# Refills of the second experts issued by ScalarE, masks and router weights behind the first inputs, two small products and fewer half transfers in an encoder layer with 32 experts

## The chip, the cores and the metric

The kernel runs on one core of a Trainium2 chip. The metric is the device time of one execution in microseconds. It is a single program in Bass with a written-out instruction list for each engine: TensorE (PE), VectorE (DVE), ScalarE (ACT), GpSimd (POOL) and SyncE (SP), which order themselves with semaphores.

## What is computed

One encoder layer on x of 256 tokens by 1024 channels, all in float32:

```python
n = rmsnorm(x, norm1_w)
proj = n @ w_in                       # 1024 x 3584, seven column blocks of 512
a = hgrn2(q, forget_f, forget_b, v, gate)      # gated linear recurrence, both directions
b = conformer_conv(cv * sigmoid(cg))           # depthwise conv of 31 taps, LayerNorm, swish
h = x + concat(a, b) @ w_out
n2 = rmsnorm(h, norm2_w)
logits = n2 @ router_w + router_b              # 32 experts, the best 4 of each token
for each expert e, its tokens xb:
    hdn = xb @ w1[e] + b1[e]                   # 1024 -> 2048
    act = min(glu, 7) * sigmoid(1.702 * min(glu, 7)) * (clip(lin, -7, 7) + 1)
    y = act @ w2[e] + b2[e]                    # 1024 -> 1024
h = h + gate * y summed over the experts of a token
out = rmsnorm(h, final_norm_w)
```

The weights of an expert are 12 MiB, those of all 32 are 402.7 MB.

## The kernel before

**The front.** SP loads x, a few constants and then w_in, in seven column blocks in the order CV, CG, FF, FB, QZ, IV, GZ, each in two halves of 1 MiB (positions 0 to 13 of the ring; CV is positions 0 and 1, CG 2 and 3), and w_out in four. PE projects block by block. The CV and CG parts are made in turn; for the first two parts of CV it does the lower halves first. VectorE makes the convolution tap by tap (L691), then q, then the levels of the recurrence in turn with PE. ScalarE issues five loads of its own after its fourth part of nT (L439 to L443): the rest of the constants, the masks, the router weights, the router bias and the weights of the second norm. VectorE waits for three of these before it begins the convolution and multiplies the router weights by the norm weights (L747). The masks are loaded into a piece of the ring which before that is scratch of ScalarE's row sums.

**Routing.** After the output projection PE turns rows of h into columns, makes the logits, and issues two products of 512 columns that nobody reads (`keep_clock`, L1305). VectorE chooses the experts, PE ranks the tokens (L1336 to L1342) and gathers the tokens of the first two experts in quarters (L1379).

**The experts.** They are taken in pairs n = 0 to 15, each with up to 64 tokens: expert 2n in columns 0 to 63 and expert 2n+1 in columns 64 to 127 of the array. A pair has 8 up-steps and 4 down-steps. A step multiplies with one 1 MiB slot of either expert (L1421) and counts `s_mm` up by one. The order is the up-steps of pair n, then the down-steps of pair n-1. The ring has 18 slots of 1 MiB, taken two at a time as 9 doubles. A *unit* j is a double: 2 MiB of one expert, for two steps in a row. Units 2m (k = 0, the first expert) and 2m+1 (k = 1, the second) serve the same two steps. There are 192. The first nine are loaded as the front sets ring slots free. Each later one takes the slots of unit j-9, and may be issued when the step that last reads them is done:

```python
def released(j, side):
    return HALF * ((j - DOUBLES) // 2) + (HALF if side is None else side + 1)
```

So units 2m+1 and 2m+2 are freed by the same steps. Units in `IN_HALVES` are issued as two transfers of 1 MiB with a release and a semaphore each (rows of 8 KB), the others as one of 2 MiB (rows of 16 KB). Halves are the units 9 to 35 and the last 24. SP issues all of them in the order of their release (L361 whole, L365 halves), the last half in two pieces (L370), and then the weights of the final norm (L374).

**ScalarE in the experts' part.** Ahead of its loop over the pairs it copies the four quarters of the first pair's tokens (L573) and the first pair's gates (`gates_copy(0, 0)`, L564; PE makes them after up-step 2, L1391). In the loop it copies the next pair's tokens (L557, behind up-steps 4 and 5) and gates, evacuates the up-products (L531, L537), makes two sigmoids (L550) and evacuates the down-products of the pair before (L543). The final products are combined at L1468 and added to h at L991.

Of the kernel before, what the change touches and what calls it, by code (L numbers as in the profile page):

```python
# [30 lines left out]
ALU = mybir.AluOpType  # L31
# [3 lines left out]
P = 128  # L35
T = 256
NT = T // P
# [59 lines left out]
FIRST = [3, 4, 5, 0, 6, 7, 8, 1, 2]  # L97
FINAL = FIRST[len(UNITS) % DOUBLES]
X_RING = [s for s in FIRST if s != FINAL][:X_DOUBLES]
IN_HALVES = set(range(DOUBLES, 4 * DOUBLES)) | set(range(len(UNITS) - 24, len(UNITS)))  # L100


def released(j, side):
# [19 lines left out]
def encoder_layer(nc, x, w_in, w_out, w1, w2, prm, dww, b1, b2, router_w, router_b,  # L123
# [17 lines left out]
    with keep:  # L141
# [146 lines left out]
        def unit_slot(j, side):  # L288

            return HALF * FIRST[j % DOUBLES] + side  # L290
# [18 lines left out]
        def small(k):  # L309

            return ps[:, (6, 7, 5)[k % 3], 0:T].rearrange("p (a j) -> p a j", j=SUB)

        block = keep.enter_context(nc.Block())


        @block.sync
        def _(sp):
# [6 lines left out]
            def load_front(pos, src):  # L324
                part = slice(4 * (pos % 2), 4 * (pos % 2) + 4)
                sp.dma_start(ring[:, pos % F_SLOTS].rearrange("p (c n) -> p c n", c=4), src[:, part, :])\
                  .then_inc(full[pos % F_SLOTS], 16)

            for i, col in enumerate(W_IN_COLUMNS):
                for pos in (2 * i, 2 * i + 1):  # L330
                    if pos >= F_SLOTS:
                        sp.wait_ge(proj, (pos - F_SLOTS) // 2 + 1)
                    load_front(pos, w_in_v[:, :, col * CW:(col + 1) * CW])
            for i in range(2):
                for pos in (2 * (N_IN + i), 2 * (N_IN + i) + 1):
                    sp.wait_ge(proj, (pos - F_SLOTS) // 2 + 1)
                    load_front(pos, w_out_v[:, :, i * CW:(i + 1) * CW])

            def weight(e, kind, c):

                view = (w1_v, w2_v)[kind]
                return view[e, c] if isinstance(e, int) else view[bass.ds(e, 1), c].rearrange("e p n -> p (e n)")

            for j, side in transfers()[:-1]:
                n, kind, c, k = UNITS[j]
                slot = unit_slot(j, side or 0)
                if j >= DOUBLES:
                    sp.wait_ge(s_mm, released(j, side))
                elif slot < 2 * N_IN - F_SLOTS:
                    sp.wait_ge(proj, N_IN)  # L350
                elif slot < 2 * N_FRONT - F_SLOTS:
                    sp.wait_ge(hprod, H * (3, 5)[slot // 2 - 1])
                elif slot < F_SLOTS:
                    sp.wait_ge(proj, slot // 2 + 1)
# [61 lines left out]
        def _(act):  # L416
# [18 lines left out]
            for c in range(C // 2):  # L435
                act.wait_ge(xT_ok, c // 2 + 1)
                a.activation(nT[:, c, :], ps[:, 4 + c // 2, (c % 2) * T:(c % 2 + 1) * T], ACT.Copy, scale=n1w[:, c:c + 1])\
                 .then_inc(nT_act, 1)
            act.dma_start(cst[:, K_IOTA:K_END], consts[:, K_IOTA:K_END]).then_inc(r_in, 16)  # L439
            act.dma_start(msk_f, masks).then_inc(m_in, 16)  # L440
            act.dma_start(rw[:], router_w.rearrange("(c p) e -> p c e", p=P)).then_inc(r_in, 16)
            act.dma_start(rb[:], router_b.partition_broadcast(P)).then_inc(r_in, 16)
            act.dma_start(nrow[:], norm2_w.partition_broadcast(P)).then_inc(w2r_in, 16)  # L443

            act.wait_ge(sc_ok, 1)
            a.activation(lbs[:, 2:4], lbs[:, 0:2], ACT.Exp).then_inc(sc_ok, 1)
# [78 lines left out]
            def evacuate_glu(n):  # L525
                act.wait_ge(s_mm, done(n, UP, C - 1))
                if isinstance(n, int) and n == 0:
                    act.wait_ge(tabled, 1)
                else:
                    act.wait_ge(s_tg, 2 * n)  # L530
                a.activation(hid[:, 0, :], pair(0), ACT.Copy).then_inc(s_evg, 1)  # L531
# [20 lines left out]
            def x_copy(n, buf, hf):  # L552
                act.wait_ge(s_xps, 2 * n + hf + 1)
                if isinstance(n, int) and n >= 2:
                    act.wait_ge(s_mm, done(n - 2, UP, C - 1))
                src = ps[:, 7, :].rearrange("p (c s) -> p c s", c=4)
                a.activation(xg[:, buf, 4 * hf:4 * hf + 4], src, ACT.Copy)\  # L557
                 .then_inc(s_x, 1)

            def gates_copy(n, buf):  # L560
                act.wait_ge(s_gps, n + 1)
                if isinstance(n, int) and n >= 3:
                    act.wait_ge(s_comb, PIECES * (n - 2))
                a.activation(gsel[:, buf], ps[:, 7, 0:NT * P].rearrange("p (i t) -> p i t", i=NT), ACT.Copy)\  # L564
                 .then_inc(s_gt, 1)
# [17 lines left out]
            a.activation(gT, ps[0:E, 4, 0:T], ACT.Copy).then_inc(gT_sb, 1)  # L583
            x_copy_first(3)
            gates_copy(0, 0)
            for n in range(PAIRS):
                if n + 1 < PAIRS:
                    for hf in (0, 1):
                        x_copy(n + 1, (n + 1) % 2, hf)
                    gates_copy(n + 1, (n + 1) % 3)  # L590
                evacuate_glu(n)
                evacuate_linear(n)
                for hf in (0, 1):
                    sigmoid(n, hf)
                if n > 0:
                    evacuate_out(n - 1)
            act.wait_ge(tabled, 1)
            n_more = act.value_load(nextra[0:1, 0:1], min_val=0, max_val=EXTRA)
            act.wait_ge(s_comb, PIECES * (PAIRS - 1))
# [35 lines left out]
        def _(dve):  # L635
# [106 lines left out]
                                  msk[:, BASE:BASE + 1, :].to_broadcast([P, H * NT, P]),  # L742
                                  pair(2).rearrange("p (a t) -> p a t", t=P)).then_inc(lev, 1)

            dve.wait_ge(r_in, 48)
            for c in range(C):
                last = w.tensor_scalar(rw[:, c, :], rw[:, c, :], n2w[:, c:c + 1], None, ALU.mult)  # L747
            last.then_inc(rw_ok, 1)
            dve.wait_ge(fills, 6)
            conv_input(0)  # L750
            conv_input(1)
# [6 lines left out]
            conv(2, 6, 26)  # L758
            forget(1)
            conv(2, 26, TAPS)  # L760
            dve.wait_ge(ev_act, QZ + 1)
            w.tensor_tensor(q[:], heads(pair(QZ % 2)), sA, ALU.mult).then_inc(ev_dve, 1)
            dve.wait_ge(ev_dve, 1)
# [306 lines left out]
        def _(pe):  # L1070
# [229 lines left out]
                              start=(c == 0), stop=(c == C - 1))  # L1300
                return last

            def keep_clock():

                mm(ps[:, 5, :], ident, cst[:, 0:512], start=True, stop=True)  # L1305

            for order in range(6):
                head_out(order)
# [18 lines left out]
                head_out(order)  # L1327
            logits(1, 1, 0)
            rows_to_columns(1, 1, 1)
            logits(1, 1, 1).then_inc(lgt_ps, 1)  # L1330
            keep_clock()
            keep_clock()

            pe.wait_ge(sel_ok, 1)
            s = rt[:, 7]
# [285 lines left out]
```

## Time and profile before

| | |
|---|---|
| time, median of 3 runs | 1111.97 us (1109.78 to 1113.19) |
| the profiled execution | 1111.73 us, span 1109.8 us |
| PE, DVE, ACT busy | 1047.2, 315.6, 138.1 us |
| HBM read | 425.01 MB |
| mean granted TensorE clock | 0.982 |

A profile is one execution. PE, DVE, ACT and POOL are the busy times of the engines, PEld the weight loads beside the matmuls. Matmul ends are modelled, so that a busy PE is not PE at its peak. In the rows below, SPq and ACTq are the sequencers of SP and ScalarE, at which transfers are issued. A DMA share is the mean busy share of the core's 16 DMA engines. A matmul in float32 stands as more than one record.

### The profile page before, as it was taken

To read this page: it belongs to the slowest core of one execution; us is meant where nothing else is said; L and a number is where in the kernel's file an instruction comes from. 1 tells how busy PE (TensorE), PEld (TensorE's weight loads), DVE (VectorE), ACT (ScalarE), POOL (GpSimd) and SP (SyncE) were. 2 spreads that over 40 slices of the span, in tenths; PEclk is the share of its full clock that TensorE was granted. 3 is DMA by queue.
4 is the path that set the end of the run, shared out by engine and by line. 5 is a ranking of instruction groups with operands and counts; after the bars stand their busy time and mean duration, and the time that the engine had idled before them with its cause. 6 is when DMAs were issued, how large, how long until landed. Compare 5 with 4: busy or idle time off the path is not lost.

```text
span 1109.8 us, 13153 instructions
## 1 busy us (share of the span) xinstructions
PE 1047.2 (94%) x5578; PEld 470.8 (42%) x5578; DVE 315.6 (28%) x723; ACT 138.1 (12%) x212; POOL 2.8 (0%) x12
## 2 busy tenths in 40 slices
PE   8999999999999999989899999898998989989987
PEld 7885755443434343434343333333343424333332
DVE  1987563232222212122221212030202121221223
ACT  3012212101010101100101010101010101101012
POOL 1000000000000000000000000000000000000000
PEclk9999999999999999989999999999999999989999
DMA  9942366999999999999999999999999999999993
GB/s 343 355 152 106 154 250 262 415 418 420 421 427 428 428 427 427 429 426 427 429 425 429 428 428 428 428 427 427 428 428 428 426 428 430 423 422 421 421 420 149
DMA packets 47916, 426.95 MB, mean 385 GB/s; under 512 B 5604, under 2 KB 6032, under 8 KB 16880
## 3 DMA queue, kind: packets, MB, share of 16 engines
q1 hardware_dynamic: 46096, 424.32, 91.5%
q10 hardware_dynamic: 1760, 1.75, 0.5%
q8 instruction: 47, 0.77, 0.3%
q14 instruction: 13, 0.11, 0.0%
HBM read 425.01 MB, written 1.05 MB: 384 GB/s over the span
## 4 chain that ended last, share of the span: by engine, by line
PE 69%; DMA 28%; DVE 1%; issue 1%; ACT 1%; SPq 0%; DVEq 0%
PE ps L1421 43%; DMA ring<-in_w 27%; PE ps L1363 5%; PE ps L1117 5%; PE ps L1468 4%; PE ps L1102 2%; DMA ring<-in_w_in 1%; PE ps L1113 1%; PE ps L1201 1%; PE ps L1450 1%; PE ps L1217 1%; PE ps L1440 1%; PE ps L1160 1%; PE ps L1391 1%; PE ps L1379 1%
## 5 line engine op out<-in xcount | busy, mean ns | idle before, releaser
L1421 PE MATMUL ps<-ring,xg 128*64 128x512 f32 x2096 | 480.9, 601 | 17.2 <-DMA ring<-in_w 10.0
L1421 PEld LDWEIGHTS ps<-ring,xg 128*64 128x64 f32 x2096 | 144.3, 137 | 287.9 <-issue 280.1
L1421 PE MATMUL ps<-ring,aT 128*64 128x512 f32 x960 | 227.4, 622 | 29.0 <-issue 27.6
L952 DVE TENSOR_TENSOR glu<-ps,b1T 128x256 f32<-128x256 f32 x64 | 24.2, 420 | 435.7 <-PE ps L1440 435.7
L1421 PEld LDWEIGHTS ps<-ring,aT 128*64 128x64 f32 x960 | 75.1, 142 | 157.3 <-issue 155.0
L991 DVE TENSOR_TENSOR h<-h,ps 128x512 f32<-128x512 f32 x64 | 44.0, 688 | 235.0 <-PE ps L1468 235.0
L557 ACT ACTIVATE xg<-ps 128x512 f32<-128x512 f32 x30 | 17.9, 597 | 426.0 <-PE ps L1363 426.0
L1468 PE MATMUL ps<-y,gsel 128*128 128x512 f32 x128 | 70.7, 640 | 0.0
L1363 PEld LDWEIGHTS ps<-sel,n 128*128 128x128 f32 x480 | 55.8, 191 | 24.3 <-issue 24.3
L1363 PE MATMUL ps<-sel,n 128*128 128x128 f32 x480 | 61.5, 281 | 0.0
L1117 PE MATMUL ps<-nT,ring 128*128 128x256 f32 x256 | 56.6, 381 | 0.0
L1117 PEld LDWEIGHTS ps<-nT,ring 128*128 128x128 f32 x256 | 48.2, 190 | 6.5
L691 DVE SCALAR_TENSOR_TENSOR ring<-ring,dwT 128x256 f32<-128x256 f32 x120 | 47.8, 475 | 0.0
L550 ACT ACTIVATE sig<-glu 128x512 f32<-128x512 f32 x32 | 20.1, 630 | 202.9 <-DVE glu L963 202.9
L1468 PEld LDWEIGHTS ps<-y,gsel 128*128 128x128 f32 x128 | 19.4, 188 | 50.4 <-issue 50.4
L1102 PE MATMUL ps<-nT,ring 128*128 128x256 f32 x128 | 28.0, 380 | 2.6 <-DMA ring<-in_w_in 2.6
L1440 PEld LDWEIGHTS ps<-cst,hid 128*128 128x128 f32 x128 | 16.7, 195 | 26.3 <-issue 26.3
L1102 PEld LDWEIGHTS ps<-nT,ring 128*128 128x128 f32 x128 | 24.2, 190 | 6.2 <-issue 3.0
L531 ACT ACTIVATE hid<-ps 128x1024 f32<-128x1024 f32 x16 | 16.4, 1023 | 83.3 <-PE ps L1421 83.3
L952 DVE TENSOR_TENSOR lin<-ps,b1T 128x256 f32<-128x256 f32 x64 | 24.0, 416 | 8.1 <-PE ps L1450 8.1
L1450 PEld LDWEIGHTS ps<-cst,hid 128*128 128x128 f32 x128 | 18.8, 189 | 16.7 <-issue 16.7
L1440 PE MATMUL ps<-cst,hid 128*128 128x128 f32 x128 | 22.8, 300 | 0.0
(205 smaller groups left out, 480.5 us busy)
## 6 DMA issues: line engine op xcount, KB each, us to landing
ring<-in_w SPq DMA_DIRECT2D x141, 2048.0 KB, 30.9
ring<-in_w SPq DMA_DIRECT2D x101, 1024.0 KB, 17.5
ring<-in_w_in SPq DMA_DIRECT2D x14, 1024.0 KB, 15.8
ring<-in_w_out SPq DMA_DIRECT2D x4, 1024.0 KB, 9.2
h<-in_x SPq DMA_DIRECT2D x2, 512.0 KB, 4.1
ring<-in_w SPq DMA_DIRECT2D x2, 512.0 KB, 24.7
nrow<-in_norm_w ACTq DMA_DIRECT2D x1, 512.0 KB, 13.7
ring<-in_final_w SPq DMA_DIRECT2D x1, 512.0 KB, 21.1
```

The lines of the kernel that those rows point to most:

```text
L550: a.activation(sig[:, part], glu[:, part], ACT.Sigmoid, scale=ALPHA).then_inc(s_sig, 1)
L557: a.activation(xg[:, buf, 4 * hf:4 * hf + 4], src, ACT.Copy)\
L691: ins = w.scalar_tensor_tensor(out=acc[:, c, :], in0=u[:, c, tap:tap + T], scalar=wt, in1=acc[:, c, :], op0=ALU.mult, op1=ALU.add)
L952: last = w.tensor_tensor(dst[:, :, at], src[:, :, at], b1T[:, part, bass.ds(es[k], 1)].to_broadcast([P, 4, BLK]), ALU.add)
L991: w.tensor_tensor(h[:, t, cols], h[:, t, cols], ps[:, bank, :], ALU.add).then_inc(s_sum, 1)
L1102: last = mm(ps[:, order, 0:T], ring[:, 2 * i + k // 4, (k % 4) * CW + c * P:(k % 4) * CW + (c + 1) * P], nT[:, k, :], start=(k == 0), stop ...
L1117: last = mm(ps[:, base + part // 2, o:o + T], wt[c][:, part * P:(part + 1) * P], nT[:, c, :], start=(c == 0), stop=(c == C - 1))
L1363: last = mm(ps[:, 7, c * P:(c + 1) * P], n2[:, t, d:d + P], sel[:, t, :], start=(t == 0), stop=(t == NT - 1))
L1421: last = mm(ps[at, bank, :], x[:, chunk, at], ring[:, slot, part * CW:(part + 1) * CW], start=(chunk == 0), stop=(chunk == C - 1))
L1440: last = tr(ps[:, 6, c * P:(c + 1) * P], chunk_of(hid[:, GLU], 4 * hf + c), ident)
L1450: last = tr(ps[:, 6, c * P:(c + 1) * P], chunk_of(hid[:, LIN], 4 * hf + c), ident)
L1468: mm(ps[:, bank, :], gsel[:, buf, t, :], y[:, half * CW:(half + 1) * CW], start=True, stop=True)\
```

## The change

Four edits:
- The five loads that ScalarE issued are issued by SP: the masks after the two halves of CG, behind a wait for both row sums; the rest of the constants, the router weights and bias after FF; the second norm's weights after FB. VectorE scales the router weights after the convolution instead of ahead of it.
- Of the units from 9 on, those with k = 1 are issued by ScalarE, each behind a wait for the count of its release, at places written into its loop over the pairs. Its sigmoids move in among them. The last half of unit 191 stays with SP.
- `keep_clock` gets a size; one product of 128 columns is added ahead of the last part of the second logits, and one of 256 after the two of 512.
- Only the last 8 units come in halves at the end, not the last 24.

```diff
-IN_HALVES = set(range(DOUBLES, 4 * DOUBLES)) | set(range(len(UNITS) - 24, len(UNITS)))
+IN_HALVES = set(range(DOUBLES, 4 * DOUBLES)) | set(range(len(UNITS) - 8, len(UNITS)))
...
+                if i == CG:
+                    sp.wait_ge(rms1, NT)
+                    sp.dma_start(msk_f, masks).then_inc(m_in, 16)
+                if i == FF:
+                    sp.dma_start(cst[:, K_IOTA:K_END], consts[:, K_IOTA:K_END]).then_inc(r_in, 16)
+                    sp.dma_start(rw[:], router_w.rearrange("(c p) e -> p c e", p=P)).then_inc(r_in, 16)
+                    sp.dma_start(rb[:], router_b.partition_broadcast(P)).then_inc(r_in, 16)
+                if i == FB:
+                    sp.dma_start(nrow[:], norm2_w.partition_broadcast(P)).then_inc(w2r_in, 16)
...
                 slot = unit_slot(j, side or 0)
+                if j >= DOUBLES and k == 1:
+                    continue
...
             x_copy_first(3)
             gates_copy(0, 0)
+            def refill(n, kind, c):
+                count = done(n, kind, c)
+                for j, side in transfers()[:-1]:
+                    if j >= DOUBLES and UNITS[j][3] == 1 and released(j, side) == count:
+                        ...
+                        act.wait_ge(s_mm, count)
+                        (one dma_start, whole or half)
+
             for n in range(PAIRS):
+                for c in range(4):
+                    refill(n, UP, c)
+                    if n == 1 and c < 2:
+                        sigmoid(0, c)
+                for hf in (0, 1):
+                    refill(n, UP, 4 + hf)
+                    if n + 1 < PAIRS:
+                        x_copy(n + 1, (n + 1) % 2, hf)
+                refill(n, UP, 6)
                 if n + 1 < PAIRS:
-                    for hf in (0, 1):
-                        x_copy(n + 1, (n + 1) % 2, hf)
                     gates_copy(n + 1, (n + 1) % 3)
+                refill(n, UP, 7)
                 evacuate_glu(n)
                 evacuate_linear(n)
-                for hf in (0, 1):
-                    sigmoid(n, hf)
-                if n > 0:
-                    evacuate_out(n - 1)
+                if n == 0:
+                    continue
+                for c in range(STEPS[DOWN]):
+                    refill(n - 1, DOWN, c)
+                    if c - (n + 1 < PAIRS) in (0, 1):
+                        sigmoid(n, c - (n + 1 < PAIRS))
+                evacuate_out(n - 1)
...
             rows_to_columns(1, 1, 1)
+            keep_clock(P)
             logits(1, 1, 1).then_inc(lgt_ps, 1)
             keep_clock()
             keep_clock()
+            keep_clock(T)
```

## Rows read from the trace of the kernel before

**Rows 1.** The page: busy time and share, and 40 equal slices of the span.
```profile
PE 1047.2 (94%) x5578; PEld 470.8 (42%) x5578; DVE 315.6 (28%) x723; ACT 138.1 (12%) x212; POOL 2.8 (0%) x12
...
DMA  9942366999999999999999999999999999999993
```

**Rows 2.** Windows: busy us of each engine (instructions), granted clock, DMA share, GB/s.
```profile
205.00:300.00 95.00, 94.67 (x446) 36.64 (x442) 23.53 (x56) 11.86 (x16) 0.00 (x0) 1.00 1.01 420
300.00:420.00 120.00, 120.00 (x572) 46.47 (x572) 23.54 (x56) 14.52 (x20) 0.00 (x0) 1.00 1.01 427
1000.00:1080.00 80.00, 73.57 (x330) 26.25 (x328) 16.04 (x34) 9.37 (x12) 0.00 (x0) 1.00 1.01 421
```

**Rows 3.** The chain that ended last: start us, us, what.
```profile
41.28 41.44 PE ps L1117 x192
...
529.30 29.60 DMA ring<-in_w
...
1052.68 27.29 DMA ring<-in_w
...
1094.75 3.46 PE ps L1542 x16
```

**Rows 4.** Timeline of the front: start us, us, engine, line, what [idle before <-releaser].
```profile
6.92 0.29 ACT L431 ACTIVATE ssum<-ssum,eps 128x1 f32<-128x1 f32 x1
...
10.65 7.07 PE L1102 MATMUL ps<-nT,ring 128*128 128x256 f32 x32
...
10.84 0.44 ACTq L440 DMA_DIRECT2D ring<-in_masks  x1
...
20.33 19.88 PE L1102 MATMUL ps<-nT,ring 128*128 128x256 f32 x91 [2.60 <-DMA ring<-in_w_in]
...
26.66 1.26 DVE L747 TENSOR_SCALAR rw<-rw,prmT 128x32 f32<-128x32 f32 x8 [8.46 <-DMA rb<-in_router_b]
...
83.88 1.22 DVE L762 TENSOR_TENSOR q<-ps,cat 128x1024 f32<-128x1024 f32 x1 [4.61 <-ACT cat L478]
```

**Rows 5.** Windows of the front, columns as in rows 2.
```profile
10.00:16.00 6.00, 6.00 (x33) 5.38 (x32) 2.01 (x7) 1.41 (x5) 0.00 (x0) 1.00 1.06 389
...
30.00:40.00 10.00, 10.00 (x48) 8.81 (x47) 10.00 (x27) 1.15 (x3) 0.00 (x0) 1.00 1.05 386
```

**Rows 6.** Timeline of the routing, PE.
```profile
173.44 0.41 PE L1336 MATMUL ps<-rt,cst 128*128 128x32 f32 x2 [0.79 <-DVE rt L879]
...
174.58 0.68 PE L1341 MATMUL ps<-cst 128*128 128x256 f32 x2
...
175.86 3.68 PE L1379 MATMUL ps<-sel,n 128*128 128x128 f32 x16 [0.17 <-DVE sel L937]
...
183.05 1.16 PE L1379 MATMUL ps<-sel,n 128*128 128x128 f32 x8
```

**Rows 7.** Window of the first gather, columns as in rows 2.
```profile
176.00:178.00 2.00, 2.00 (x10) 2.00 (x11) 1.62 (x8) 0.03 (x1) 0.00 (x0) 0.50 0.02 4
```

**Rows 8.** Timeline of the first refills: SP's queue and ScalarE.
```profile
183.16 0.81 SPq L365 DMA_DIRECT2D ring<-in_w  x2
...
188.06 0.80 SPq L365 DMA_DIRECT2D ring<-in_w  x2
...
193.09 0.38 ACT L564 ACTIVATE gsel<-ps 128x256 f32<-128x256 f32 x1 [3.51 <-PE ps L1391]
```

**Rows 9.** Window of the first refills, columns as in rows 2.
```profile
188.00:194.00 6.00, 6.00 (x34) 2.62 (x34) 0.83 (x4) 0.77 (x2) 0.00 (x0) 1.00 1.01 423
```

**Rows 10.** The last half's two pieces: issue ns min/median/max, first and last start.
```profile
L370 SPq DMA_DIRECT2D ring<-in_w x2: 2134/3218/4303, 1066.0 to 1068.2; - x2
...
DMA to landing us min/median/max: 24.2/24.7/25.1
```

**Rows 11.** Issues and landings: queue, count, KB each, median us to landing.
```profile
ring<-in_w_in SPq DMA_DIRECT2D x14, 1024.0 KB, 15.8
...
ring<-in_masks ACTq DMA_DIRECT2D x1, 448.0 KB, 8.7
```

More of the change, by code:

```diff
@@ L311, in small, with weight @@
             return ps[:, (6, 7, 5)[k % 3], 0:T].rearrange("p (a j) -> p a j", j=SUB)
+        def weight(e, kind, c):
+            view = (w1_v, w2_v)[kind]
+            return view[e, c] if isinstance(e, int) else view[bass.ds(e, 1), c].rearrange("e p n -> p (e n)")
         block = keep.enter_context(nc.Block())
@@ L337, in _ @@
                     load_front(pos, w_out_v[:, :, i * CW:(i + 1) * CW])
-            def weight(e, kind, c):
-                view = (w1_v, w2_v)[kind]
-                return view[e, c] if isinstance(e, int) else view[bass.ds(e, 1), c].rearrange("e p n -> p (e n)")
             for j, side in transfers()[:-1]:
@@ L438, in _ @@
                  .then_inc(nT_act, 1)
[L439 to L443, printed above, removed]
             act.wait_ge(sc_ok, 1)
@@ L585, in _ @@
             gates_copy(0, 0)
-            for n in range(PAIRS):
+            def refill(n, kind, c):
+                count = done(n, kind, c)
+                for j, side in transfers()[:-1]:
+                    if j >= DOUBLES and UNITS[j][3] == 1 and released(j, side) == count:
+                        slot = unit_slot(j, side or 0)
+                        m, kind_in, c_in_unit, k = UNITS[j]
+                        act.wait_ge(s_mm, count)
+                        if side is None:
+                            act.dma_start(ring[:, slot:slot + HALF].rearrange("p s n -> p (s n)"),
+                                          weight(2 * m + k, kind_in, c_in_unit)).then_inc(full[slot], 16)
+                        else:
+                            cols = slice(side * 4 * CW, (side + 1) * 4 * CW)
+                            act.dma_start(ring[:, slot], weight(2 * m + k, kind_in, c_in_unit)[:, cols])\
+                               .then_inc(full[slot], 16)
+            for n in range(PAIRS):
+                for c in range(4):
[7 more added lines that the diff above has]
+                refill(n, UP, 6)
                 if n + 1 < PAIRS:
-                    for hf in (0, 1):
-                        x_copy(n + 1, (n + 1) % 2, hf)
                     gates_copy(n + 1, (n + 1) % 3)
+                refill(n, UP, 7)
                 evacuate_glu(n)
                 evacuate_linear(n)
-                for hf in (0, 1):
-                    sigmoid(n, hf)
-                if n > 0:
-                    evacuate_out(n - 1)
+                if n == 0:
[5 more added lines that the diff above has]
+                evacuate_out(n - 1)
             act.wait_ge(tabled, 1)
@@ L743, in merge_base @@
                                   pair(2).rearrange("p (a t) -> p a t", t=P)).then_inc(lev, 1)
[L745 to L748, printed above, removed]
             dve.wait_ge(fills, 6)
@@ L760, in _ @@
             conv(2, 26, TAPS)
+            dve.wait_ge(r_in, 48)
+            for c in range(C):
+                last = w.tensor_scalar(rw[:, c, :], rw[:, c, :], n2w[:, c:c + 1], None, ALU.mult)
+            last.then_inc(rw_ok, 1)
             dve.wait_ge(ev_act, QZ + 1)
@@ L1301, in logits, with keep_clock @@
                 return last
-            def keep_clock():
-                mm(ps[:, 5, :], ident, cst[:, 0:512], start=True, stop=True)
+            def keep_clock(n=512):
+                mm(ps[:, 5, 0:n], ident, cst[:, 0:n], start=True, stop=True)
             for order in range(6):
```

## The prediction

> **What bounds the kernel now.** I read the page's shares and slices first [rows 1]. The reader is to see that from the eighth slice on the DMA engines are full in every slice, while PE, 94% busy too, is busy by a modelled end. The windows by stage separate the two [rows 2]: from 205 us to 1080 us the DMA share is 1.01, and the rate has two levels, 420 to 421 GB/s where refills come in halves (205 to 300, 1000 to 1080) and 427 GB/s where they come whole. PE is busy 100% up to 420 us and 92% in the last of them, where the DMA has no gap. The chain of waits [rows 3] says the same: from 529 us on it has ten pieces of 26 to 34 us of "DMA ring<-in_w", and the last of them ends at 1052.68 + 27.29 = 1079.97 us. From there PE runs through to 1094.75 + 3.46 = 1098.2, and the final norm and store follow. So three things can move the end: when the stream of refills starts, its rate, and how much of the stream lies behind the last transfer for which PE waits. A 1 MiB half takes 1.049 MB / 421 GB/s = 2.49 us, a whole unit 2.097 / 427 = 4.91 us.
>
> The profiled execution has a span of 1109.8 us and took 1111.73 us, so 1.9 us lie outside; it is 0.2 us under the median of the three runs, 1111.97. A measurement can tell about 0.3%, 3.3 us, from no change.
>
> **Masks and router weights behind the first inputs.** Before, ScalarE issues five loads, the masks at 10.84 us, together 224 + 448 + 128 + 16 + 512 KB = 1.36 MB, while the first four input halves are under way; PE ends the parts that it can do at 17.72 (10.65 + 7.07) and waits until 20.33 for the next weights, 2.6 us [rows 3, 4]. Afterwards the masks go behind position 3 in SP's own queue (the second half of column block CG, for which PE waits) and the rest behind positions 5 and 7. At 386 to 389 GB/s [rows 5] most of the 1.36 MB goes from in front of position 3; x, the small constants and four halves are 5.4 MB, and the stall needs only 1.0 MB (2.6 us) less to vanish. The chain is PE without a break from 20.33 to 41.28 + 41.44 = 82.7 us [rows 3, 4], and what follows hangs on it, so everything moves up: -2.6 us (bounds -2.6 and 0). SP's new wait for both row sums ends at about 7.2 us (6.92 + 0.29, ScalarE's root of the second one) [rows 4]; even at 389 GB/s at most 2.8 of the 5.4 MB have gone by then, so nothing starves. Behind it in SP's queue stand the third column block, needed by PE only at 41 us, and later ones. VectorE's scaling of the router weights (1.26 us) moves behind the convolution: VectorE had waited 8.46 us for the loads, until 26.66, and now starts the convolution as soon as its input is there, and it idled 4.61 us before q at 83.88 [rows 4]. So it costs nothing; without that cover it would be 1.3 us.
>
> **Two small products.** PE idles 0.79 us before 173.44, and the 16 matmul records of the first gather then take 3.68 us; eight later ones take 1.16 [rows 6]. The granted clock was 0.50 in 176 to 178 us, the 1.2 GHz level, against 1.00 later [rows 2, 7]. The new 256-column product is L1341's again, 0.68 us of overlapping records, and fits into the idle 0.79; the 128-column one, half of that, lies where PE waits for VectorE's copy of the last columns of h. They cost nothing while those gaps last, and 1.0 us otherwise. If the clock stays at 2.4 GHz the gather gives back 3.68 - 2.2 = 1.5 us. Bounds -1.5 and +1.0; little idle is left, but before 20.33 PE idled 2.6 us and the clock reads 1.00 behind it [rows 4, 5], so idle alone does not decide. I take -1.5, a little better than even.
>
> **Fewer halves.** 16 units, 33.6 MB, come whole instead of in halves: 33.6/421 - 33.6/427 = 1.1 us less DMA [rows 2]. Near the end the fifteenth pair's up-steps must wait for both halves; the four down-steps that follow are 2 x 2.49 = 4.98 us of DMA each, more than PE needs for one (a step 3.6 us and a transposition), and take the lag up. -1.1 us (bounds -1.2 and +1).
>
> **Second experts' refills through ScalarE: the start.** A refill in ScalarE's program stands behind everything ahead of it. The first stands behind the fourth quarter's copy and `gates_copy(0, 0)`, which runs at 193.09 to 193.47. SP issued two halves at the end of each step, at 183.16, 188.06 and so on [rows 8]. Of each pair one is k = 1. After the change SP still sends one half at 183.2 and one at 188.1, ScalarE its three only from 193.5. The engines, which had no gap from 188 to 194 [rows 9], have 2.49 us of work for each 4.9 us: two halves, 2 x 2.49 = 5.0 us, are not moved. The stream is full from there to its end, so they are missing at the end: +5.0 us (bounds +4, where the fuller queues close small gaps that the engines had while each step freed just what they could move, and +5.4).
>
> Later ScalarE is on time: each of its waits in a pair (copies of x behind steps 4 and 5, gates behind 6, evacuations behind 7, sigmoids behind down-steps) ends before the next count for which a refill waits. 109 refills at 0.4 us are 44 us of an engine that is 12% busy [rows 1]; an evacuation starts 0.4 us later, with two down-steps before its result is transposed. An issue is that short with little outstanding (two took 0.81 us) [rows 8], and 2.1 to 4.3 us where SP had some ten halves outstanding [rows 10]; each queue now holds about half as many. If ScalarE did block, x copies and evacuations would be late by up to that.
>
> **The order in which refills land.** A step needs unit 2m (k = 0) and 2m+1 (k = 1), and the release frees 2m+1 together with 2m+2. In one queue 2m+1 lands first. In two that share the engines it lands no sooner than 2m+2, and since SP alone was served for two halves at the start and the two queues then get equal work, SP's stream stays ahead by one unit more. In the middle this only moves PE later against a stream that is full anyway. At the end it counts. Now the step at 1080 has five halves behind it (190 first, 189 second, 190 second, both of 191), 5 x 2.49 = 12.4 us, which fits the last landing at 1068.2 + 24.2 = 1092.4 [rows 10]. Afterwards SP's are all down when 189's first half lands, and two of ScalarE's are behind it, 5.0 us. PE still has its 1098.2 - 1080.0 = 18.2 us of steps to do from that landing, so the end moves by 12.4 - 5.0: +7.5 us (three halves of 2.49). Bounds: 0 if the engines serve transfers in the order of issue; +2.5 if SP is ahead by one half only; +8.7 if the 0.5 MB of final weights go ahead too. That the queues share is what the row of the masks shows: issued at 10.84 behind several MB of SP's, they landed in 8.7 us, where SP's own took a median of 15.8 [rows 11]; that is nearest to sharing, so I take +7.5. The Trainium skill ("DMA: Bandwidth & Descriptors", section "Queues, rings and completion order") says that each engine goes round the queues that have work, a packet at a time. By that rule the term is 7.5, by order of issue 0; the landing of the masks agrees with the rule.
>
> **Sum:** -2.6 - 1.5 - 1.1 + 5.0 + 7.5 = +7.3 us, on 1111.7: 1119.0 us.
>
> **Rivals.** (a) The likeliest, as summed, 0.50: 1115.5 to 1123. (b) Landing order hardly matters (term 0 to 2.5): the sum is -0.2 to +2.3, 1111.5 to 1114, no change that can be told; 0.20. For it: the last halves landed 24 to 25 us after their issue [rows 10], and a memory of the order of issue could lie in so long a queue. (c) Faster: two queues hide a cost per row. From 8 KB to 16 KB rows the rate goes from 421 to 427; a row's fixed part is what remains, 16 x 8192 B/421 GB/s = 311 ns, 16 x 16384/427 = 614 ns, so 303 ns for 8 KB more, 8.7 ns fixed, and without that 433 GB/s. Over 895 us of stream this is up to 12 us less, 1107; from 432 GB/s on (7.3 + 3.3 = 10.6 us less) the kernel is faster by over 0.3%. Against it: from 10 to 16 us, with both queues at work, the rate was 389, and with SP's alone 386. Also faster, without any rate: the ordering term and the late start both fail, -5.2 us, 1106.5. Together 0.20. The Trainium skill, same page, section "Issuing engines are not separate DMA queues", says that transfers of all issuing engines share the 16 DMA engines and that a second queue saves only issue time; rows 5 agree. (d) The two streams disturb each other, or ScalarE's issue blocks: 1% of 895 us is 9 us more, 1128; 0.10.
>
> **How the numbers follow.** Slower by over 0.3% (above 1115.3): 0.50 + 0.10 = 0.60, faster 0.20, same 0.20. The range of (a) is 1115.5 to 1123; 8 in 10 takes in (b) and the nearer half of (c): 1106 to 1124.
>
> **What would show it.** PE contiguous from 10.65 past 20 us; first step at about 175.4 instead of 179.5 if the clock stays up, the gather in about 2.2 us; ScalarE's first refill right behind its gates copy, about 10 us behind SP's, and two DMA holes of 2 to 3 us in between; near the end the wait of pair 15's first down-step at about 1087, with about 5 us of DMA behind it. Wrong if the rate in the whole-unit stage is 430 or more, if the landings of k = 1 are not behind those of k = 0, or if holes at the start are made up.

## The result: 0.23% slower, and the profile after

The changed kernel took 1113.62 us (median of 20 runs, 1111.3 to 1117.1), the kernel before 1111.15 us (median of 20, 1109.21 to 1113.19). The ratio is 1.0023, 95% interval 1.0015 to 1.003: slower by 2.5 us, under the 0.3% bound and far from the forecast of 7.3 us. The profiled execution took 1114.55 us with a span of 1112.6, which is 2.8 us over that of the kernel before; the two can be compared step by step.

The page of the changed kernel: busy time, DMA share of 40 slices, the two queues (packets, MB, share; q1 is SP's, q10 ScalarE's), and issues with their median us to landing. It answers to [rows 1] and [rows 11].

```profile
PE 1045.0 (94%) x5582; PEld 471.5 (42%) x5582; DVE 315.9 (28%) x723; ACT 138.3 (12%) x212; POOL 2.8 (0%) x12
DMA  9943356999999999999999999999999999999992
q1 hardware_dynamic: 29712, 233.78, 50.8%
q10 hardware_dynamic: 15840, 192.29, 40.9%
...
ring<-in_w SPq DMA_DIRECT2D x83, 2048.0 KB, 17.9
ring<-in_w ACTq DMA_DIRECT2D x74, 2048.0 KB, 30.7
ring<-in_w ACTq DMA_DIRECT2D x35, 1024.0 KB, 21.2
ring<-in_w SPq DMA_DIRECT2D x34, 1024.0 KB, 13.2
```

The last column is what to look at: a whole unit that SP issues lands 18 us after its issue, one that ScalarE issues 31 us after it, though each queue carries 60 units in the stage of whole units (350 to 940 us).

The timeline of the changed kernel in the front, the routing and the first refills (start us, us, engine, line, what, idle before), for [rows 4], [rows 6] and [rows 8]:

```profile
7.34 1.50 SPq L341 DMA_DIRECT2D ring<-in_masks  x1
10.69 19.53 PE L1135 MATMUL ps<-nT,ring 128*128 128x256 f32 x88
...
170.74 0.41 PE L1371 MATMUL ps<-rt,cst 128*128 128x32 f32 x2 [0.37 <-DVE rt L912]
...
173.16 2.05 PE L1414 MATMUL ps<-sel,n 128*128 128x128 f32 x16 [0.17 <-DVE sel L970]
...
178.84 33.54 SPq L376 DMA_DIRECT2D ring<-in_w  x8
...
188.76 0.38 ACT L570 ACTIVATE gsel<-ps 128x256 f32<-128x256 f32 x1 [3.51 <-PE ps L1426]
188.77 8.56 ACTq L605 DMA_DIRECT2D ring<-in_w  x5
```

PE runs from 10.69 us without the wait at 20.33; the gather takes 2.05 us; the first release is at 178.84 instead of 183.16, 4.3 us sooner. ScalarE's first refill is issued at 188.77, right behind its gates copy and 9.9 us behind SP's.

Windows of the changed kernel, columns as in [rows 2], for [rows 2], [rows 5] and [rows 9]:

```profile
10.00:16.00 6.00, 6.00 (x33) 5.38 (x32) 2.72 (x11) 2.78 (x6) 0.00 (x0) 1.00 1.05 388
178.00:184.00 6.00, 6.00 (x33) 2.52 (x30) 0.00 (x0) 0.64 (x2) 0.00 (x0) 1.00 0.50 175
184.00:188.00 4.00, 4.00 (x23) 1.64 (x22) 0.00 (x0) 0.38 (x1) 0.00 (x0) 1.00 0.70 262
188.00:194.00 6.00, 6.00 (x32) 2.56 (x32) 2.50 (x10) 0.38 (x1) 0.00 (x0) 1.00 0.77 291
...
178.00:200.00 22.00, 22.00 (x118) 9.79 (x116) 6.63 (x23) 2.00 (x5) 0.00 (x0) 1.00 0.75 291
200.00:295.00 95.00, 94.21 (x444) 36.73 (x442) 23.54 (x56) 11.86 (x16) 0.00 (x0) 1.00 1.01 421
295.00:420.00 125.00, 118.88 (x554) 46.46 (x552) 23.55 (x56) 12.58 (x18) 0.00 (x0) 0.99 1.01 427
```

The holes at the start are there. The 22 us from the first release on carried 22 x 291 = 6.40 MB; the kernel before carried 384 GB/s x 22 = 8.45 MB in its own (183 to 205 us, the row below). As one window begins 0.84 us ahead of the release and the other 0.16, 0.68 us at 427 GB/s or 0.29 MB is an artefact, and 1.76 MB, 4.1 us, were not moved. Later the rates are 421 and 427 GB/s, those of [rows 2]: two queues are no faster than one.

```profile
183.00:205.00 22.00, 22.00 (x120) 10.01 (x120) 6.62 (x23) 2.00 (x5) 0.00 (x0) 1.00 0.95 384
```

The chain of the changed kernel at its end, for [rows 3]:

```profile
953.65 29.66 DMA ring<-in_w
983.45 3.65 PE ps L1456 x16
...
1032.42 3.65 PE ps L1456 x16
...
1083.24 3.65 PE ps L1456 x16
...
1097.89 3.46 PE ps L1577 x16
```

The last piece that the profile calls DMA ends at 983.3 us; that of [rows 3] ended at 1079.97. From 1032.42 us on PE runs without a gap to the last four down-steps at 1083.24 (0.68 us idle in front of them). So the time is made up thus (profiled executions): the last ring half landed at 1066.3 + 24.0 = 1090.3 us (before 1092.4, [rows 10]), 2.1 us sooner, and from there to the end of the last step it was 11.1 us (before 5.8), 5.3 us more. -2.1 + 5.3 = +3.2, and the last step ended at 1097.89 + 3.46 = 1101.35 instead of 1098.2.

```profile
L381 SPq DMA_DIRECT2D ring<-in_w x2: 379/426/472, 1065.8 to 1066.3; - x2
...
DMA to landing us min/median/max: 23.1/23.6/24.0
```

### The profile page after: what moved, and what is told of

It reads as the page before. It is cut to its first block, busy times and chain, and to the rows that moved or that the text cites. A ratio compares the mean times of both kernels' runs of the same rounds, so it can differ in the third digit from the quotient of the medians.

```text
span 1112.6 us, 13145 instructions
## 1 busy us (share of the span) xinstructions
PE 1045.0 (94%) x5582; PEld 471.5 (42%) x5582; DVE 315.9 (28%) x723; ACT 138.3 (12%) x212; POOL 2.8 (0%) x12
## 3 DMA queue, kind: packets, MB, share of 16 engines
q1 hardware_dynamic: 29712, 233.78, 50.8%
## 4 chain that ended last, share of the span: by engine, by line
PE 64%; DMA 32%; DVE 1%; issue 1%; ACT 1%; DVEq 0%; ACTq 0%; POOL 0%; POOLq 0%
PE ps L1456 38%; DMA ring<-in_w 32%; PE ps L1398 5%; PE ps L1150 5%; PE ps L1503 3%; PE ps L1135 3%; PE ps L1146 1%; PE ps L1234 1%; PE ps L1485 1%; PE ps L1250 1%; PE ps L1193 1%; PE ps L1426 1%; PE ps L1109 1%; PE ps L1475 0%; PE ps L1414 0%
## 6 DMA issues: line engine op xcount, KB each, us to landing
ring<-in_w SPq DMA_DIRECT2D x2, 512.0 KB, 23.6
```

## The experiments

Three questions: what is each part worth by itself; why do ScalarE's refills land so much later than SP's; and why does that, with the late start, cost 6 us and not 12.5. "Before" beside them took 1111.43 us (E1 to E4), 1111.52 (E5 to E8) and 1111.72 (E9 to E12). Ratios are to it, with 95% intervals. The times are medians; each view is of one profiled execution.

### One part at a time

**E1, the front alone** (label e1_front_only). Before, with only this part of the change:

```diff
+                if i == CG:
+                    sp.wait_ge(rms1, NT)
+                    sp.dma_start(msk_f, masks).then_inc(m_in, 16)
...
-            act.dma_start(msk_f, masks).then_inc(m_in, 16)
```

> The kernel before with only the masks, constants, router weights and norm weights moved into SP's queue (and the scaling of the router weights behind the convolution). Theory of the prediction: PE does not wait at 20.33 us, the first up-step comes 2.6 us earlier, and since the stream of refills is full from there to its end, the whole 2.6 us arrive: ratio 0.9977. Rival: the front moves, but the stream's end does not follow by as much, because the engines have small gaps near the start of the stream in any case: half of it or less, ratio 0.999 or above.

1107.43 us, ratio 0.997 (0.9957 to 0.9983). The stall is 0.77 us where it was 2.60, and in this execution the gather ran at full clock too (2.05 us from 173.88).

**E2, the two products alone** (label e2_clock_only).

```diff
+            keep_clock(P)
             logits(1, 1, 1).then_inc(lgt_ps, 1)
...
+            keep_clock(T)
```

> The kernel before with only the two small products. Theory of the prediction: the clock stays at its 2.4 GHz level through the first gather, whose 16 records take about 2.1 instead of 3.7 us, and 1.5 to 1.6 us arrive at the end: ratio 0.9986. Rival: the clock stayed up in the changed kernel only because the front had moved; here the gather is slow in at least one of the executions and the time is unchanged, ratio 1.000.

1110.03 us, ratio 0.9986 (0.9975 to 0.9998), about 1.5 us less. Gather 2.05 us, and the idle before the ranks 0.36 us.

**E3, fewer halves alone** (label e3_halves_only).

```diff
-... | set(range(len(UNITS) - 24, len(UNITS)))
+... | set(range(len(UNITS) - 8, len(UNITS)))
```

> The kernel before with only 8 instead of 24 halves at the end. Theory of the prediction: 33.6 MB go at 427 instead of 421 GB/s, 1.1 us less, ratio 0.999. Rival: the coarser grain makes the fifteenth pair's steps late by up to 2.5 us and this is not taken up before the end, ratio 1.001 to 1.002.

1111.94 us, ratio 1.0005 (0.999 to 1.002): nothing. PE waits 4.83 us at once for a whole unit, and then runs through to the last down-steps, whose first waits for ScalarE. The timeline of E3:

```profile
1053.44 9.65 PE L1421 MATMUL ps<-ring,xg 128*64 128x512 f32 x32 [4.83 <-DMA ring<-in_w]
...
1080.53 3.66 PE L1421 MATMUL ps<-ring,xg 128*64 128x512 f32 x16 [0.68 <-ACT y L543]
```

The last row is the step at 1080.10 of the kernel before, which waited there for a transfer. In E3 it waits for `y`, ScalarE's evacuation of the fifteenth pair's product: its weights are there already. The stream ends sooner (the last ring half landed at 1090.7 us against 1092.4), but PE does not.

E3 also speaks on the clock. It has no new product, its idle time before the ranks is 0.79 us as in [rows 6], and yet its gather took 2.05 us:

```profile
174.75 0.41 PE L1336 MATMUL ps<-rt,cst 128*128 128x32 f32 x2 [0.79 <-DVE rt L879]
...
177.17 2.05 PE L1379 MATMUL ps<-sel,n 128*128 128x128 f32 x16 [0.17 <-DVE sel L937]
```

E4, with an idle time of 0.80, took 3.68. In E1 the granted clock was 0.50 from 169 to 171 us and 1.00 again at the gather. So without the products the gather is slow in some executions and not in others, and the gain of E2 is an average over them.

**E4, ScalarE's refills alone** (label e4_scalar_only): before, with the two loops that issue refills as in the change, and 24 units in halves at the end.

```diff
+                if j >= DOUBLES and k == 1:
+                    continue
...
+                refill(n, UP, 6)
```

> The kernel before with only the second experts' refills issued by ScalarE. The changed kernel is 2.5 us slower; if the three other edits bring 2.6 + 1.6 + 1.1 = 5.3 us, this edit costs 7.8: 4.1 us of stream lost at the start (1.7 MB less moved in the first 22 us of refills by the windows of the changed kernel) and the rest by the order of landing. Ratio 1.007. Rival: the order costs nothing by itself and the others bring less than their traces say: then this one costs the 4.1 us of the start only, ratio 1.0037.

1116.39 us, ratio 1.0044 (1.0026 to 1.0062): +4.9 us. **E5, the change without them** (label e5_without_scalar), that is E1, E2 and E3 together:

> The changed kernel with all refills back in SP's queue: the front, the small products and the 8 halves only. The edits measured alone gave -0.30%, -0.14% and +0.05%. If they add: ratio 0.996, 1107. Rival (the three do not add, since the order in which the last steps get their weights hides part of them): 0.998 or above.

1107.82 us, ratio 0.9968 (0.9954 to 0.9982). Beside the change's 1.0023, ScalarE's refills cost 0.55 points, 6.1 us. This part is the whole loss; all else gains 3.6 us. The prediction had 12.5 for this part and 5.2 for the rest (4.1 without the halves).

### Why ScalarE's transfers land later

In the stage of whole units the lag is 12.5 us (views of the issue lines, from 350 to 940 us, in the changed kernel: issue ns, first and last start, then landing):

```profile
L601 ACTq DMA_DIRECT2D ring<-in_w x60: 361/362/365, 355.1 to 933.5; - x60
...
DMA to landing us min/median/max: 26.7/30.7/33.4
```

```profile
L372 SPq DMA_DIRECT2D ring<-in_w x60: 327/328/331, 355.1 to 933.5; - x60
...
DMA to landing us min/median/max: 15.3/18.2/20.7
```

Also read from them: ScalarE never blocks, an issue takes it 0.36 us. The prediction put the lag down to SP's head start at the start. A rival is that the hardware favours one of the queues, another that the late first issue is all of it. E6 exchanges the queues, E7 takes the head start away.

**E6, first experts to ScalarE** (label e6_first_to_scalar).

```diff
-                if j >= DOUBLES and k == 1:
+                if j >= DOUBLES and k == 0:
...
-... UNITS[j][3] == 1 and released(j, side) == count:
+... UNITS[j][3] == 0 and released(j, side) == count:
```

> The changed kernel with the roles of the queues exchanged: ScalarE issues the refills of k = 0, SP those of k = 1. The loss at the start stays as it is (ScalarE is as late, 1.7 MB or 4.1 us). What changes is which stream lags. Theory (order of landing): now the late stream is the one that the release frees for the pair after, so unit 2m+1 no longer waits behind 2m+2; the lag of what a step needs shrinks by two units, and of the 5.7 us that the changed kernel lost between the last landing and the last step most comes back: ratio 0.999 against the kernel before, the changed kernel has 1.0023. Median landing times of k = 0 longer than of k = 1, and no wait of PE for DMA before about 400 us. Rival (order does not matter, only ScalarE's lateness does): same time as the changed kernel, 1.002.

1110.68 us, ratio 0.9999 (0.9991 to 1.0008). ScalarE's median is 33.3 us and SP's 30.4 in the whole-unit stage: exchanged, the gap is 2.9 us instead of 12.5, so ScalarE's queue as such is not the slower one by 12.5. The time is 2.7 us under the changed kernel's by the ratios, with intervals that do not meet, and there is still no gain over one queue.

**E7, the start by SP** (label e7_start_by_sp): SP sends the second experts' refills too, up to the third step.

```diff
-                if j >= DOUBLES and k == 1:
+                if j >= DOUBLES and k == 1 and released(j, side) > 3:
...
+... and released(j, side) > 3 and released(j, side) == count:
```

> The changed kernel with the three halves of k = 1 that are free before ScalarE has copied the first gates (counts 1 to 3) issued by SP. Theory: the holes of the DMA between 179 and 190 us vanish, 4.1 us; and SP's stream has no head start of one unit, so the lag in order is one unit instead of two and the end gives back another 2 to 3 us: ratio 0.9965 or so. Rival (the start is made up somewhere anyway): 1.001 to 1.002.

1112.96 us, ratio 1.0013 (1.0003 to 1.0022). The holes are smaller: 359 GB/s over the 22 us, against 291.

```profile
178.00:200.00 22.00, 22.00 (x120) 9.81 (x118) 6.63 (x23) 2.00 (x5) 0.00 (x0) 1.00 0.92 359
```

It gained 1.1 us by the ratios, with intervals that overlap. And the head start explains the lag only while refills are halves: from 192 to 300 us both queues' medians are 11.9 us, the gap is gone; yet from 350 us on they are 19.7 and 30.5. It opens at about 300 us, where the units turn from halves to whole ones. The packets show how. Queues of E7 between 310 and 330 us (packets, MB, share), when SP's queue was at whole units (16 KB rows) and ScalarE's still had halves (8 KB rows) in it:

```profile
q1 hardware_dynamic: 404, 5.38, 63.4%
q10 hardware_dynamic: 404, 3.14, 37.6%
```

The same number of packets from either queue, and 1.7 times the bytes from SP's. So the queues get equal numbers of rows, and the one that is first at the longer rows gets more bytes until the other is there too; the lead stays from then on, as equal rows bring equal bytes. The changed kernel shows the same between 302 and 322 us:

```profile
q1 hardware_dynamic: 479, 5.02, 59.6%
q10 hardware_dynamic: 478, 3.45, 41.4%
```

There a gap was open before: the halves issued from 260 to 290 us landed like this.

```profile
ring<-in_w SPq DMA_DIRECT2D x6, 1024.0 KB, 17.2
ring<-in_w ACTq DMA_DIRECT2D x6, 1024.0 KB, 24.3
```

So of the changed kernel's 12.5 us, 7.1 are from the start, and the passage from halves to whole units adds 5.4. E6 has the mirror image. Its gap is 6.3 us at that place (17.3 and 23.6), but there ScalarE's queue is first at the whole units, and from 310 to 330 us it gets more bytes for as many packets; the gap shrinks to the 2.9 us:

```profile
q10 hardware_dynamic: 431, 4.66, 55.2%
q1 hardware_dynamic: 435, 3.90, 46.4%
```

The Trainium skill ("DMA: Bandwidth & Descriptors", section "Queues, rings and completion order") says that an engine goes round the queues that have work, a packet each turn; its packet is a group of descriptors. The 404 and 404 records, which the profile calls packets and which are rows here, agree with equal turns; how many rows make a turn no run here shows. The Trainium skill, same page, section "Issuing engines are not separate DMA queues", says that issuing from several engines saves only the time of the issue. The 421 and 427 GB/s, with one queue and with two, agree.

**E10, whole units from the start** (label e10_whole_from_start) tests this: E7 without the passage from halves to whole units.

```diff
-IN_HALVES = set(range(DOUBLES, 4 * DOUBLES)) | set(range(len(UNITS) - 8, len(UNITS)))
+IN_HALVES = set(range(len(UNITS) - 8, len(UNITS)))
```

> As e7 (the first refills of k = 1 by SP), but units 9 to 35 come whole, so that no queue passes from 8 KB rows to 16 KB rows in the middle. In e7 the two queues' landings were within 1 us of each other until 300 us (median 17.2 and 17.6 from issue) and 11 us apart behind the change of size (17.4 to 20 against 29 to 31). Theory (the engines take one row from each queue in turn, so the queue that comes to 16 KB rows first gets twice the bytes while the other still has 8 KB rows): with one size the gap between the queues' medians stays under 3 us to the end of the whole units, PE's step that e7 begins at 981 us comes 5 to 8 us earlier against its stream. Rival (SP is favoured in the steady state whatever the rows): the gap is 10 us or more again. The time itself: the first refill is freed one step later, 4.9 us in which nothing is moved, and 27 units save some 2 us: about that of e7 or 1 to 4 us less.

The gap is gone for the whole stage, and from 302 to 322 us packets and bytes are equal (views of E10 as above):

```profile
L601 ACTq DMA_DIRECT2D ring<-in_w x61: 361/362/363, 349.8 to 937.7; - x61
...
DMA to landing us min/median/max: 25.8/30.3/33.1
```

```profile
L372 SPq DMA_DIRECT2D ring<-in_w x61: 327/328/328, 349.8 to 937.7; - x61
...
DMA to landing us min/median/max: 25.6/30.2/32.9
```

```profile
q1 hardware_dynamic: 294, 4.29, 50.5%
q10 hardware_dynamic: 293, 4.28, 50.3%
```

So no queue is favoured, and the gap of E7 comes from the passage. The time is 1110.49 us, ratio 0.9995 (0.9983 to 1.0006), 2 us below E7 (the intervals just overlap), though a whole unit is released later and the 22 us of the start carried only 283 GB/s. The passage back shows the mechanism the other way round. In E4 the medians of SP and ScalarE are 18.7 and 31.2 us at 900 to 930 us, and for halves 24.8 and 26.7 at 960 to 990, 34.6 and 34.8 at 1020 to 1070: there SP's queue is first at the short rows, and ScalarE's catches up.

### Why a lag of 12.5 us and a late start cost only 6

**E8, the end by SP** (label e8_end_by_sp): ScalarE's refills end at unit 143.

```diff
-                if j >= DOUBLES and k == 1:
+                if j >= DOUBLES and k == 1 and j < 144:
```

> The changed kernel with units from 144 on (the last four pairs' worth, 48 units) all issued by SP in the order of release, as before the change. The start is as in the changed kernel, 4.1 us lost. Theory: the lag by order is a matter of the last ring only; ScalarE's backlog is served within 30 us, the order is then that of release, and the 5.7 us come back: ratio 0.998. Rival (the lag that PE has picked up by then stays): 1.002.

1111.47 us, ratio 0.9994 (0.9979 to 1.0009). **E9, E7 and E8 together** (label e9_start_and_end_by_sp):

> The changed kernel with both repairs: the first three halves of k = 1 and all units from 144 on by SP. e7 alone moved the last landing by some 2.5 us but the end by only 0.8 to 1.1, because the last twelve steps ran at PE's own pace; e8 alone gave 3.2 us. Theory: with the order repaired at the end the stream decides again, so the start's loss shows in full: 1.0023 less 0.3% (e8) less 0.2 to 0.35%, ratio 0.996 to 0.9975, as without ScalarE's queue (0.9968). Rival (the start's loss never counts): 0.9994, as e8.

1109.4 us, ratio 0.998 (0.9969 to 0.9991). By the ratios the order at the end costs 3.2 us (change against E8) or 2.7 (change against E6), the start 1.1 (change against E7) to 1.6 (E8 against E9); 3.2 and 1.6 make 4.8, and 1.3 us are left to E5. The intervals overlap in the two comparisons for the start and in that of E9 with E5. The prediction had 7.5 and 5.0.

Where the 7.5 went is seen at the last transfers. The first of the last four down-steps needs the first half of unit 189, and the prediction had two halves behind it, 5.0 us. In the changed kernel ScalarE issued it at 1055.6 us:

```profile
L605 ACTq DMA_DIRECT2D ring<-in_w x1: 361/361/361, 1055.6 to 1055.6; - x1
...
DMA to landing us min/median/max: 25.3/25.3/25.3
```

It landed at 1080.9 us. SP's first half of unit 190, freed by the same step, was issued at 1055.5 and took 24.9 us, to 1080.4. So SP was no longer ahead, and four halves were still to come (the second ones of 189 and 190 and both of 191), up to 1090.3. The issues from 1000 us on say the same; the median us to landing is in the last column:

```profile
ring<-in_w SPq DMA_DIRECT2D x8, 1024.0 KB, 24.8
ring<-in_w ACTq DMA_DIRECT2D x7, 1024.0 KB, 25.4
```

SP's queue is the first to come back to short rows, so its lead goes the way it came; E4's medians above show the same. The same count in the other runs (E11 and E12 are described below; us of one profiled execution each):

| run | 189's first half lands | last ring half lands | between | the step begins | and waits for |
|---|---|---|---|---|---|
| before | 1080.0 | 1092.4 | 12.4 | 1080.10 | the transfer |
| E11, one queue | 1078.0 | 1090.4 | 12.4 | 1078.11 | the transfer |
| E5, one queue | 1075.3 | 1087.9 | 12.6 | 1076.63 | `y` |
| E4, two queues | 1088.4 | 1097.8 | 9.4 | 1088.62 | the transfer |
| E12, two queues | 1081.8 | 1091.4 | 9.6 | 1081.88 | the transfer |
| change, two queues | 1080.9 | 1090.3 | 9.4 | 1083.24 | `y` |
| E6, queues exchanged | 1077.8 | 1090.4 | 12.6 | 1077.88 | the transfer |
| E10, two queues, whole units from the start | 1078.2 | 1090.6 | 12.4 | 1078.39 | the transfer |

E4's execution was the slowest of its seven, 3.4 us over their median.

In E4, E12 and the change about 3 us less of the stream lie behind that transfer, one half and not three. With the queues exchanged, so that the half which the step needs is SP's, nothing is lost, and neither is in E10, where the queues were level ahead of the passage back and SP's then fell behind (33.0 us to landing against 28.2). That is the order term: 3 us.

The last ring half, counted from the first release, landed at 911.5 us in the change and 908.6 in E5 (2.8 us later, before rounding), at 912.6 in E12 and 909.0 in E11 (3.6 later). E8 and E9 differ in the start alone and have the end in order; there it landed at 911.3 and 908.3, 3.0 apart. So this is the late start. E7 shows where it is not seen: it landed at 911.0, because PE, at its own pace, freed the last slot hardly sooner (the last issue is at 1065.4 against 1066.3 us). From 1080 to 1100 us E7 moved 127 GB/s and the change 162, 0.7 MB or 1.6 us less, and its end was only 0.8 us earlier in the profile.

In the change the step begins 2.3 us behind its transfer, in E5 1.3. Change against E5 in the profiles, then: -0.4 from the first release, +2.8, +3.2 and +1.0 make the 1083.24 - 1076.63 = 6.6 us.

This row is of PE's timeline in E12, where PE waits for a transfer up to the last down-steps:

```profile
1081.88 3.65 PE L1456 MATMUL ps<-ring,xg 128*64 128x512 f32 x16 [0.67 <-DMA ring<-in_w]
```

and these of the changed kernel, where it does not:

```profile
1032.42 3.65 PE L1456 MATMUL ps<-ring,xg 128*64 128x512 f32 x16 [0.22 <-issue]
...
1083.24 3.65 PE L1456 MATMUL ps<-ring,xg 128*64 128x512 f32 x16 [0.68 <-ACT y L549]
```

Up to 1032 us the lag of 12.5 us counts in full: a unit of ScalarE's issued at 1002.9 us landed 29.5 us later, at 1032.4, and the step at 1032.42 began then; in E5 the same step began at 1017.47, 15.0 us sooner (12.5 of lag and 2.8 of late start make 15.3). From there to the first of the last down-steps the changed kernel needs 50.8 us and E5 59.2, because E5 waits for transfers (0.75 us at 1027.58 and 4.85 at 1049.67, where the matmuls behind the wait took 9.5 instead of 7.1 us; the granted clock was 0.67 from 1048 to 1058). So 8.3 us are made good, and 6.6 arrive at the end. That PE does not wait is not what keeps the cost low: in E12 it does, and ScalarE's refills cost as much.

### The best of both, and the last term

**E11, the front and the products, no more** (label e11_front_and_clock), all refills by SP, 24 units in halves:

> The kernel before with the front and the small products, 24 halves, all refills by SP. The two alone gave -0.30 and -0.14%. If both arrive: ratio 0.9955, the best version of all. Rival (the halves matter as in the prediction, so that the version with 8 is the better one): above 0.9968, which the version with 8 halves gave.

1107.52 us, ratio 0.9962 (0.9948 to 0.9977): 4.2 us less than before, the best kernel of the study beside E1 and E5, whose intervals overlap with its own. **E12, the change with 24 units in halves at its end** (label e12_24_halves):

```diff
-... | set(range(len(UNITS) - 8, len(UNITS)))
+... | set(range(len(UNITS) - 24, len(UNITS)))
```

> The changed kernel with 24 instead of 8 halves at the end. Theory: with the refills of k = 1 behind, the passage from 16 KB to 8 KB rows serves ScalarE's queue twice as fast for a while and closes the gap (in e4 the medians went from 31.2 against 18.7 us to 34.8 against 34.6), and a step can start on its halves; e4 with the front and the products added should be 1.0044 - 0.0046 = 1.000 against the kernel before, where the changed kernel has 1.0023. So fewer halves cost 0.2% beside the second queue. Rival (halves at the end are worth as little as they were alone, +0.05%): 1.002 again.

1113.15 us, ratio 1.0014 (1.0005 to 1.0023). Beside E11 ScalarE's refills cost 5.8 us, as in the other setting 6.1, though PE waits for transfers to the end in both E11 and E12. Fewer halves gain nothing in either (0.9968 against 0.9962 without ScalarE's refills, 1.0023 against 1.0014 with them; the intervals overlap).

## Why the prediction was too high

- **What bounds the kernel**: the stream, as read, but in the changed kernel only up to about 1032 us. Behind that PE ran at its own pace, up to 2.3 us behind the weights.
- **Masks and router weights, -2.6 us**: right. The first release came 4.3 us sooner, against 2.6 + 1.5 = 4.1. Alone it gave 0.3%, 3.3 us, of which some is the gather's clock in those executions. VectorE's later scaling cost nothing that could be seen.
- **Two small products, -1.5 us**: right in size (0.9986), with the reservation that the gather also ran at full clock without them, in E1 and E3.
- **Fewer halves, -1.1 us**: wrong. As DMA time it may be there, but it lies where PE then waits for both halves at once and the end is gated by `y`. E3, E12 and E5 each say nothing or a little more. The stated upper bound of +1 was the nearer one.
- **ScalarE's start, +5.0 us**: the mechanism and the holes were right, 4.1 us of stream by the windows instead of 5.0; ScalarE was never blocked, so rival (d) did not happen. The stream's end moved by 2.8 to 3.6 us; the ratios give the late start 1.1 to 1.6, with intervals that overlap.
- **Order of landing, +7.5 us**: the direction was right, the size was not. In the middle the lead was not "one unit more" but 12.5 us, two and a half units, 7.1 from the start and 5.4 from the row sizes. At the end, where alone it counts, it was 0.5 us, and the term was 3 us.
- **Rival (c), two queues hide a cost per row**: refuted, 427 GB/s again. **Rival (b), landing order hardly matters** had the right time, and its 0 to 2.5 us is near the 3 that the order cost. It did not have PE's own 2.3 us behind the transfer, and the stream ended 1.9 us sooner than summed (-2.1 against -0.2); that these nearly cancel is luck.

The step that failed is the order term: "SP's are all down when 189's first half lands, and two of ScalarE's are behind it, 5.0 us". It carried SP's lead from the start to the end of the stream. What the runs showed in its place: the two queues were level when they were back at halves (24.8 and 25.4 us to landing), 9.4 us of the stream were behind that transfer and not 5.0, and the term was 12.4 - 9.4 = 3.0 us in place of 7.5. The prediction had this case among its bounds, +2.5 "if SP is ahead by one half only", and among its signs of being wrong, that the landings of k = 1 are not behind those of k = 0. The start was sized too high as well, 5.0 us against 2.8 to 3.6. A third step missed without making the cost smaller: the last down-steps were to begin at the landing, and in the changed kernel they began 2.3 us behind it, when `y` was there. The two ScalarE terms, 12.5 us together, were 5.8 to 6.1.

In the profiled executions the sum is this: first release -4.3, holes +4.1, fewer halves at most -1.1, an unassigned -0.8, makes the -2.1 of the last half's landing; then +5.3 of distance, 3.0 of it the order and 2.3 PE's own lateness. What the unassigned 0.8 us are stays open, as do the 1.3 us between E9 and E5, whose intervals overlap. So does what decides in which executions the clock falls at the gather. The four single parts add to -0.30 - 0.14 + 0.05 + 0.44 = +0.05% against the measured +0.23%; each has an interval of 0.12 to 0.18 points on either side, so that no interaction is shown by it.

## What to carry to other kernels

A second issuing queue on a stream that already fills the DMA engines brings no bandwidth and changes the order of landing. If both queues must serve one step, put the transfer that the step needs last into the queue that is ahead, or keep one queue: of the eight settings with two queues tried here, none was faster than the same kernel with one. And before a lag between two queues is put on the end of the kernel, count which transfers are still to land behind the last one that the compute engine needs, at that place: a lag from the middle of the stream need not be there any more. Look too for the last wait for a transfer in the timeline; behind it the compute engine's own pace counts.

## What the hardware showed that was not expected

- Two queues with work share the DMA engines by rows, not by bytes: 404 packets each carried 5.38 and 3.14 MB in 20 us, while one had 16 KB rows and the other still 8 KB ones. One such passage opened a lag of 11 us between queues with equal work (11.9 and 11.9 us to landing before, 19.7 and 30.5 after); without the passage it was 0 (30.2 and 30.3), and the passage back closed it (18.7 and 31.2, then 34.6 and 34.8).
- The TensorE clock at the first gather was down (3.68 us) in two of the profiles, before and E4, and up (2.05 us) in E3's, which had the same 0.79 us of idle time in front and the same instructions there. Single executions differ by this 1.6 us.
